# x and the peer keys: one transfer each in place of four and two

**Profiler page.** How to read it: one execution, slowest core, us unless ns; L and a number is a source line. 1 busy time by engine, 2 the same in 40 slices (tenths; PEclk the granted TensorE clock), 3 DMA queues, 4 the chain that set the end, 5 groups by cost and what they waited for, 6 DMA issues and landing times.

```text
span 281.9 us, 4206 instructions; the slowest of 8 cores (276.0 to 281.9 us)
## 1 busy us (share of the span) xinstructions
PE 173.7 (62%) x1625; PEld 120.2 (43%) x1625; DVE 142.5 (51%) x372; ACT 62.2 (22%) x117; POOL 77.2 (27%) x98
## 2 busy tenths in 40 slices
PE   2699999979999999999999884100000000007344
PEld 0287776846886886868755461000000000003101
DVE  2271547898350401010232249006899965899952
ACT  3407287075303305063110031002000010000000
POOL 3011001000003000000000017750787835777820
PEclk9998868885888888888888886555555555556557
DMA  6999999999998998999959999999899999999992
GB/s 144 306 321 331 346 335 343 341 331 350 339 337 281 329 298 291 300 325 348 352 209 342 305 360 309 311 342 312 237 315 317 330 335 346 330 325 303 314 381 79
DMA packets 17796, 87.72 MB, mean 311 GB/s; under 512 B 2248, under 2 KB 2540, under 8 KB 11504
## 3 DMA queue, kind: packets, MB, share of 16 engines
q1 hardware_dynamic: 8560, 53.89, 57.9%
q0 software_dynamic: 9216, 33.56, 36.2%
HBM read 87.31 MB, written 0.13 MB: 310 GB/s over the span
## 4 chain that ended last, share of the span: by engine, by line
PE 47%; issue 20%; DMA 10%; DVE 10%; another core or an unknown queue 8%; ACT 3%; POOL 0%; SPq 0%; ACTq 0%; DVEq 0%; POOLq 0%
PE ps L369 16%; PE ps L401 11%; PE ps L362 9%; DMA ring<-in_v_tab,mixers 4%; DMA mixers<-in_v_tab,mixers 3%; DMA xin<-in_x 3%; DVE mixers L1200 2%; PE ps L440 2%; DVE mixers L956 2%; PE ps L555 2%; PE ps L386 1%; PE ps L668 1%; PE ps L417 1%; PE ps L651 1%
## 5 line engine op out<-in xcount | busy, mean ns | idle before, releaser
L668 PE MATMUL ps<-mixers 128*32 128x256 f32 x72 | 8.4, 607 | 80.8 <-DVE mixers L1207 75.9
L369 PE MATMUL ps<-ring,xin 128*128 128x256 f32 x192 | 53.7, 450 | 0.0
L369 PEld LDWEIGHTS ps<-ring,xin 128*128 128x128 f32 x192 | 43.7, 230 | 8.0
L668 PEld LDWEIGHTS ps<-mixers 128*32 128x32 f32 x72 | 2.8, 156 | 86.1 <-issue 80.6
L1291 POOL DMA_INDIRECT mixers<-in_u_tab,mixers x16 | 15.6, 974 | 83.7 <-DVE mixers L1169 79.0
L697 ACT ACTIVATE mixers<-ps 128x256 f32<-128x256 f32 (+8 forms) x30 | 12.0, 401 | 63.6 <-PE ps L369 21.6
L401 PE MATMUL ps<-ring,xin 128*32 128x256 f32 (+2 forms) x384 | 24.3, 414 | 0.0
L1200 DVE CUSTOM_DVE_ANT_0 mixers<-ring,mixers 128x1024 f32<-128x1024 f32 x16 | 19.6, 1225 | 7.3 <-issue 3.8
L1291 POOL DMA_INDIRECT ring<-in_v_tab,mixers x16 | 18.4, 1148 | 11.7 <-issue 10.4
L1200 DVE CUSTOM_DVE_ANT_0 mixers<-mixers 128x1024 f32<-128x1024 f32 x16 | 19.6, 1224 | 0.6
L1291 POOL DMA_INDIRECT ring<-in_u_tab,mixers x16 | 16.0, 1000 | 13.0 <-DVE mixers L1152 8.9
(11 more groups left out here) (278 smaller groups left out, 238.7 us busy)
## 6 DMA issues: line engine op xcount, KB each, us to landing
ring<-in_units SPq DMA_DIRECT2D x45, 1024.0 KB, 14.4
ring<-in_units SPq DMA_DIRECT2D x4, 1036.0 KB, 20.5
mixers<-in_keys SPq DMA_DIRECT2D x2, 512.0 KB, 9.1
xin<-in_x SPq DMA_DIRECT2D x3, 256.0 KB, 5.5
xin<-in_x SPq DMA_DIRECT2D x1, 260.0 KB, 3.5
mixers<-in_u_tab,mixers POOLq DMA_INDIRECT x16
ring<-in_u_tab,mixers POOLq DMA_INDIRECT x16
mixers<-in_v_tab,mixers POOLq DMA_INDIRECT x16
```

The source lines that it names most:

```text
L369: last = mm(o[:, a * 256:(a + 1) * 256], xn[:, k, a * P:(a + 1) * P], w[:, k, :], start=(k == 0), stop=(k == KD - 1))
L668: last = mm(o[j * NQ:(j + 1) * NQ, 0:256], row_w[:, i, :], rows(n)[:, j * 256:(j + 1) * 256], start=(i == PE_ROWS[0]), stop=(i == PE_ROWS[ ...
```

**Old kernel.**

| | us |
|---|---|
| median of 3 executions | 280.22 (279.14 to 281.64) |
| profiled execution | 283.75 |
| its span on the slowest core (7) | 281.9 |
| spans of the other cores | 276.0 to 277.5 |

**Computes.**

```
q = (xc @ wq).reshape(PEER_TCHUNK, PEER_HEADS, 2, PEER_QDIM // 2)
s = jnp.einsum('thpd,hpnd->thpn', q, sub_keys)
v1, i1 = top_k(s[:, :, 0], 16);  v2, i2 = top_k(s[:, :, 1], 16)
vals, pos = top_k(all 256 sums v1 + v2, 16);  e = i1[pos // 16] * 128 + i2[pos % 16]
act = gelu(xc . u_tab[e]);  out = sum over picks of softmax(vals) * act * v_tab[e]
```

**Patch.**

```diff
-        x_loaded = [sem(f"x_loaded{i}") for i in range(XPARTS)]
+        x_loaded = sem("x_loaded")
-        keys_loaded = [sem(f"keys_loaded{i}") for i in range(2)]
+        keys_loaded = sem("keys_loaded")
...
-            key_units = [FIRST_UNIT[f"wq{half}"] + UNITS_OF[f"wq{half}"] - 1 for half in range(2)]
-            n = KD * T // XPARTS
-            for i in range(XPARTS):
-                part = slice(KD + i * n if i else 0, KD + (i + 1) * n)
-                sp.dma_start(xin[:, part], x_in[:, part]).then_inc(x_loaded[i], 16)
+            last_wq0 = FIRST_UNIT["wq0"] + UNITS_OF["wq0"] - 1
+            sp.dma_start(xin, x_in).then_inc(x_loaded, 16)
...
-                if n in key_units:
+                if n == last_wq0:
                     sp.wait_ge(*taken_by(f"up{RET}"))
-                    part = slice(8 * key_units.index(n), 8 * key_units.index(n) + 8)
-                    sp.dma_start(keys[:, part, :], keys_in[:, part, :]).then_inc(keys_loaded[key_units.index(n)], 16)
+                    sp.dma_start(keys, keys_in).then_inc(keys_loaded, 16)
...
-                pe.wait_ge(keys_loaded[half], 16)
+                if half == 0:
+                    pe.wait_ge(keys_loaded, 16)
...
             n = KD * T // XPARTS
+            act.wait_ge(x_loaded, 16)
             for i in range(XPARTS):
-                act.wait_ge(x_loaded[i], 16)
                 done(fn(xsq[:, i * n:(i + 1) * n], x[:, i * n:(i + 1) * n], ACT.Square), S["x_squared"])
...
+            dve.wait_ge(x_loaded, 16)
             for k in range(KD):
-                if k % (KD // XPARTS) == 0:
-                    dve.wait_ge(x_loaded[k // (KD // XPARTS)], 16)
                 done(ts(xg[:, k, :], xn[:, k, :], g1[:, k:k + 1], None, ALU.mult), S["xg_ready"])
...
-            for i in range(XPARTS):
-                pool.wait_ge(x_loaded[i], 16)
+            pool.wait_ge(x_loaded, 16)
```

**Effect.** New time over old: 0.9939, so faster.

The changed kernel takes **279.36 us** (median of 20 runs, 278.11 to 281.85). The kernel before, run beside it, takes 281.69 (median of 20, 279.14 to 284.27). The ratio is 0.9939, interval 0.9918 to 0.996: 0.6% faster, inside the one per cent that I called no change. Against the 281.69 of the kernel before, the change is worth 1.7 us by the ratio (281.69 x 0.0061); against the 280.22 from which I started, the new time lies 0.9 lower. The profiled execution of the changed kernel took 278.39 us.

A forecast was written before the change was run, and what follows sets the result against it. Most cores were taken as bound by DMA bytes, the slowest, core 7, setting the time. About 1.0 us from its earlier hf, keys adding nothing, took 280.2 to 279.2 us; own range 278.2 to 280.6, with rivals 276.7 to 282.3.

The forecast's parts named there:

- no change: Whole kernel: a measured time within one per cent, 2.8 us, of the old one; chance 0.67.
- x's transfer: Kernel start: x in whole rows moves faster, gaining 1.3 us on cores like 7 and 0.5 on cores like 0.
- x lands at 6.6, hf at 12.6 and 11.8: Kernel start: x complete at 6.6 us; hf's matmuls 1.0 us earlier on core 7, 0.8 later on core 0.
- the 8.5 that I named as wrong: Kernel start: the prediction is wrong if x lands past 8.5 us.
- the 250 that I named: Kernel start: a sign of the forecast was a DMA rate above 250 GB/s at 4 to 8 us.
- Core 7 keeps the 1.0 of its earlier hf: End of core 7, the slowest: about 1.0 us gained, the rest lost in its TensorE-paced dip at 140 to 150 us.
- Score0 waits 0.9: First half's score, core 1: waits 0.9 us for the larger keys load, covered by four queued weight units (12 us).
- wq1's last unit lands where the keys' second half did, score1 2.9 later: Second half's score, core 0: its last query weights land later, so it starts at 172.9 us, 2.9 later.
- The keys' part costs and gives nothing at the end: Keys in one load: same bytes; the later scores are hidden by queued weights, 3.0 us of slack and the gather backlog.
- Rival A: Half-1 gathers starve: 3.3 us of longer chain pass into an empty DMA queue, 283.5 us; chance 0.14.
- Rival B: Whole start returns (2.2 us), plus half of 1.6 us lost at core 7's 190 to 200 us: 277.2; chance 0.20.
- Rival C: Kernel start: x complete only at 9.46 us, three squares on top, hf 1.9 us late, 282.1 us; chance 0.16.

The follow-up runs named there:

- the four corners: Kernel before, only x in one load, only the keys in one load, and both, measured together on another chip: 0.9981, 0.9938 and 0.9957 of the kernel before.
- the swap: Against the kernel before, the keys' second half is loaded behind wq1's third unit, ahead of its last one: 1.0003 [0.9963, 1.0042].

**Why the prediction held, point by point.**

The predicted 279.2 against 279.36 measured, with "no change" as the likeliest class. The number is right and the reason is wrong: I had the gain at the start and nothing from the keys, and the measured gain is in the keys. That the number agrees so closely is luck. The two medians lie 2.3 us apart (1.7 by the ratio) and not 1.0, and the 280.22 that I started from, a median of three, was 1.5 below the 281.69 of twenty: two errors that cancel.

- **x's transfer (0.5 to 1.3 us).** The term is of the right size as bytes: 0.19 MB, 0.6 us on average. Core 7 moves 300 GB/s and more where it moved 116.
- **x lands at 6.6, hf at 12.6 and 11.8.** Core 7 has 6.57 and 12.69, core 0 6.22 and 11.88. The two cores whose rows I worked from come out as worked out. The others do not: core 4 has 8.56 and 14.69, which is beyond the 8.5 that I named as wrong. Three more have x later than the 6 to 7 us that I named for every core (7.35 to 7.72), and core 0 moves only 201 GB/s from 6 to 8 us, under the 250 that I named. The step that failed is taking two cores for eight. Averaged over all, the three added squares ate what the transfer won, and hf is 0.3 us later.
- **"Core 7 keeps the 1.0 of its earlier hf", so the slowest core gets it.** This step failed twice. Only x in one load measures 0.998 (1.009 in the run that is no measure of it), not 0.996. And core 7 was last in the one execution that I had the profile of, at a clock of 0.707; in 29 of 48 readings core 6 is.
- **Score0 waits 0.9.** On core 1 it starts at 154.67 after its queries' copy at 153.22. It would start 0.44 us after the copy, as on core 7, so it waits 1.0. It is hidden, as said.
- **wq1's last unit lands where the keys' second half did, score1 2.9 later.** Mis-sized: on core 0 the unit is 0.9 later and score1 0.5. I moved the unit behind the same bytes at the same rate. But the 0.52 MB no longer run at about 205 GB/s beside the gathers; they ran at the full rate earlier. This is part of the term that carries the gain: core 5 goes from 251 to 334 GB/s over those five microseconds, 0.42 MB or 1.2 us, and the mean of the cores from 297 to 322. The rest is at the first half's load, which I counted as moving at full rate.
- **The keys' part costs and gives nothing at the end.** Wrong, by all of the measured effect: 0.9944 and 0.9938 with it alone.
- **Rival A, starved gathers.** The unnamed stand on core 7 is there again and no keys are in flight. Score1's copy, then GpSimd's first half-1 gather on core 7 of the changed kernel:

```profile
181.55 0.39 ACT L694 ACTIVATE mixers<-ps 128x256 f32<-128x256 f32 x1 [3.11 <-remote]
...
186.31 0.93 POOL L1286 DMA_INDIRECT ring<-in_u_tab,mixers  x1 [4.84 <-DVE mixers L1148]
```

They come at 181.55 and 186.31 instead of 191.88 and 196.65, and the DMA queue stays full through it (share 0.99 and 306 GB/s from 190 to 200, against 0.84 and 274 in the earlier trace rows):

```profile
190.00:200.00 10.00, 0.00 (x0) 0.00 (x0) 9.07 (x25) 0.22 (x1) 8.09 (x8) 0.50 0.99 306
```

A does not happen. What releases this stand is not settled: it shows in the profiles of both kernels and of all twelve experiments, on the four cores of one die, whatever is done to the keys. On most of these cores it begins a step earlier, at ScalarE's copy of wq1. On core 7 of the changed kernel TensorE is done with wq1 at 169.04, and the copy starts only at 176.74:

```profile
167.11 1.93 PE L397 MATMUL ps<-ring,mixers 128*32 128x256 f32 x16 [2.08 <-DMA ring<-in_units]
...
176.74 0.47 ACT L815 ACTIVATE mixers<-ps,mixers 128x256 f32<-128x256 f32 x1 [18.86 <-remote]
```

So it is not something of core 7's, as I had taken it: four of the eight cores stand there in every profile.
- **Rival B** had half of it in words, "no keys transfer in flight beside the gathers any more", tied to core 7's second dip and to a gain at the start. **Rival C**, x's squares late with no gain, is what core 4 shows, and no loss shows at its end: it takes 276.0 us in that execution, as in the profile before.

Read from the four corners, the change is 1.6 us from the keys (281.98 x 0.0056), with 2.6 us on core 6 and 0.5 on the mean of the cores, and nothing measurable from x. That the two half loads were slow and the one load is not is shown, on every core, by their packets. What about them made them slow is open. That they stood alone carries a part, since half rows and short rows early, back to back, cost 0.5 and 0.7 us too much instead of 1.2 (0.9967, not clear of one, and 0.9885 from three readings); that what is left goes with the rows or with reading in pieces is argued only. The moment is not it: the early load lost as much as the late one, and the swap gained nothing. Why core 6 gains more than the rest isn't shown. The traces have it on the same slow stretch as core 5 (225 GB/s from 165 to 170 before), and it had the latest end to lose.

**What to carry to other kernels.**

A DMA share of 1.00 does not mean full speed: read GB/s beside the share in stretches no longer than the single load in question, and look for each load that moves below the rate around it. When a kernel's time is the slowest of eight cores, find out from the spans of many executions which core that is before choosing the core to work from. A load cut in two so that its first half may come sooner can cost more in the DMA engines than the sooner start is worth; where nothing waits for the first half, load it whole. Then test the place alone and the row length alone, because a change that alters both tells neither. And a loss at one core's start says little: average over the eight before setting it against the time.

**What the hardware showed that I had not expected.**

- The lone 0.5 MB load takes the engines' whole time at about 200 GB/s on core 5 (its packets of 4 KB take 307 to 332 ns), where 8 KB rows of weights around it run at about 340 (384 ns). The Trainium skill, DMA: Bandwidth & Descriptors, "Measured (HBM→SBUF, 128 partitions, SWDGE, issued from GpSimd)", says that transfers should be batched to at least 1 MiB to reach 75% of the peak. By that rule the half loads are slow, and the keys in one load is the cure. The trace agrees for the lone halves. But over a stretch of six microseconds with four loads of 256 KB each, one behind another, core 5 moves 303 GB/s, and over one with a lone load of 512 KB it moves 273, so the size of one load is not the whole of it.
- At the start the two cores of a neighbouring pair do not share alike. The kernel before, 0 to 15 us, cores 0 and 1, then cores 6 and 7:

```profile
0.00:15.00 15.00, 8.89 (x37) 4.98 (x38) 5.87 (x13) 6.09 (x9) 2.92 (x23) 1.00 0.80 259
0.00:15.00 15.00, 6.90 (x21) 2.95 (x22) 3.27 (x9) 6.09 (x9) 2.92 (x23) 1.00 0.84 233
...
0.00:15.00 15.00, 8.95 (x36) 5.02 (x37) 5.76 (x12) 6.09 (x9) 2.77 (x23) 1.00 0.81 263
0.00:15.00 15.00, 7.02 (x22) 3.06 (x23) 3.33 (x10) 6.09 (x9) 2.92 (x23) 1.00 0.85 232
```

One core of the pair is ahead by 26 and by 31 GB/s, at a lower share. The pairs 2 and 3 (259 and 225) and 4 and 5 (236 and 257) differ as much. This is what I read as "full-queue cores" and "core 7-like cores": it goes by pairs, and in the changed kernel the difference within a pair is 10 to 21.
